# The output product three tiles behind, the last head's outputs turned from SBUF, and w_out's low parts shared by GpSimd and VectorE

### Which function is being tuned?

```python
def diff_attention(h, w_in, q_g, k_g, lq1, lk1, lq2, lk2, sub_g, w_out, lambda_init):
    ...
        s = jnp.einsum('bqhmd,bshmd->bhmqs', qi, k).astype(f32) * scale
        s = jnp.where(mask, s, -jnp.inf)
        p = jax.nn.softmax(s, axis=-1)
        pd = (p[:, :, 0] - lam * p[:, :, 1]).astype(v.dtype)
        return jnp.einsum('bhqs,bshe->bqhe', pd, v)
    ...
    o = rms_norm(o, sub_g) * (1.0 - lambda_init)
    return o.reshape(B, S, H * A_V_DIM) @ w_out

def reference(x, ...):
    ...
        h = h + y
        u = rms_norm(h, norm2_g[i])
        h = h + jnp.square(jax.nn.relu(u @ mlp_w1[i])) @ mlp_w2[i]
```

### What was edited?

`OUT0` goes from 4 to 3, so that step `j` of the last head holds the product of tile `j - 3`, and one tile fewer is left for the tail. The last head's 128 columns are no longer stored and loaded for any tile: `pe_turn_o` turns them from `o_sum` in SBUF, where it did so for the last two tiles alone, and the first load of `o` and `x` is issued in step 1. VectorE makes the low parts of `w_out`'s rows 1, 3, 5 and 7 in steps 1 and 2, GpSimd the other four; ScalarE makes the last two high parts in step 2, behind the first turned tile. The places in which the MLP's factors are staged follow.

```diff
--- before.py
+++ after.py
@@ -32,7 +32,7 @@
 MASKED = -1e30
 US = 4
 BIG = 8
-OUT0 = 4
+OUT0 = 3
 
 
 
@@ -191,9 +191,9 @@
     for t in range(NT):
         if t < 3:
             group = (0, 1, 8, 9, 10)
-        elif t < 7:
+        elif t < 8:
             group = (0, 1, 2, 3)
-        elif t < NT - OUT0:
+        elif t < 12:
             group = (0, 1, 2, 3, 4, 5)
         elif t < NT - 2:
             group = (6, 7, 0, 1, 2, 3, 4, 5)
@@ -681,7 +681,9 @@
     def dve_output(dve, a):
         par = a % 2
         dve.wait_ge(o_low_set, a + 1)
-        if a >= 2:
+        if a >= ALL - NT + 2:
+            dve.wait_ge(o_turned, 2 * ((a - 2) % NT) + 2)
+        elif a >= 2:
             dve.wait_ge(o_stored[par], 16 * (a // 2))
         dve.scalar_tensor_tensor(o_sum[:, par, :], o_acc[:, 0:HD], rz[:, par, 0:1], o_tmp[:, par, :],
                                  ALU.mult, ALU.add).then_inc(o_summed, 1)
@@ -747,8 +749,8 @@
             sp.wait_ge(o_turned, 2 * t)
         else:
             sp.wait_ge(p_turned, groups_through(ALL - 2))
-        a = ALL - NT + t if t < NT - 2 else ALL - 2 * NT + t
-        cols = slice(0, D if t < NT - 2 else D - HD)
+        a = ALL - 2 * NT + t
+        cols = slice(0, D - HD)
         sp.wait_ge(o_stored[a % 2], 16 * (a // 2 + 1))
         sp.dma_start(o_row(t)[:, cols], o_dram[t * P:(t + 1) * P, cols])\
           .then_inc(o_last_loaded if t == NT - 1 else o_loaded, 16)
@@ -780,7 +782,7 @@
             for c in range(HALF):
                 kt = n * HALF + c
                 rows = o_row(t)[:, kt * P:(kt + 1) * P]
-                if t >= NT - 2 and kt == KT - 1:
+                if kt == KT - 1:
                     pe.wait_ge(o_normed, ALL - NT + t + 1)
                     rows = o_sum[:, t % 2, :]
                 last = pe.transpose(turn[:, slot_of("o", t, n), c * P:(c + 1) * P], rows, ident[:, :])
@@ -1022,13 +1024,15 @@
             t = output_tile(h, j)
             if t >= 1:
                 store_h(sp, t - 1)
-            if t >= -1:
+            if h == H - 1 and j == 1:
+                load_o(sp, 0)
+                load_x(sp, 0)
+            if t >= 0:
                 load_o(sp, t + 1)
-            if t >= -1:
                 load_x(sp, t + 1)
             if t >= 1:
                 store_u2(sp, t - 1)
-            if a >= 2:
+            if 2 <= a < ALL - NT + 2:
                 store_output(sp, a - 2)
 
         for t in range(NT - OUT0, NT):
@@ -1060,7 +1064,7 @@
         for n in range(5, NP):
             mlp.load_u(sp, 0, n)
         for par in range(2):
-            sp.wait_ge(o_stored[par], 16 * (ALL // 2 - 1))
+            sp.wait_ge(o_stored[par], 16 * (ALL - NT) // 2)
 
     def gpsimd(pool):
         pool.memset(ident[:, :], 0.0).then_inc(ident_set, 1)
@@ -1104,9 +1108,10 @@
                 low_v(pool, n)
             if j:
                 pool_output(pool, a - 1)
-            if h == H - 1 and j <= 3:
+            if h == H - 1 and j <= 2:
                 low_w_out(pool, 2 * j)
-                low_w_out(pool, 2 * j + 1)
+            if h == H - 1 and j == 2:
+                low_w_out(pool, 6)
             if output_tile(h, j) >= 0:
                 pool_factor_h(pool, output_tile(h, j))
 
@@ -1224,11 +1229,14 @@
             if a:
                 act_output_low(act, a - 1)
                 act_square_output(act, a - 1)
-            if h == H - 1 and 1 <= j <= 3:
+            if h == H - 1 and 1 <= j <= 2:
                 high_w_out(act, 2 * j)
                 high_w_out(act, 2 * j + 1)
             if t >= -1:
                 act_turned_o(act, t + 1)
+            if t == -1:
+                high_w_out(act, 6)
+                high_w_out(act, 7)
             if t >= 0:
                 act_square_h(act, t)
 
@@ -1375,11 +1383,14 @@
                 dve_turned_qk(dve, n - 1)
 
         def small_step(a, n, nb):
-            t = output_tile(*split(a))
+            h, j = split(a)
+            t = output_tile(h, j)
             dve_max(dve, a, 0, 0)
             dve_max(dve, a, 1, 0)
             for g in range(nb):
                 dve_turned_p(dve, a - 1, g)
+            if h == H - 1 and j == 1:
+                low_w_out(dve, 1)
             if t >= 0:
                 dve_residual(dve, t, 0)
             if t >= 1:
@@ -1395,8 +1406,14 @@
                 dve_turned_qk(dve, n - 1)
             if a:
                 dve_output(dve, a - 1)
+            if h == H - 1 and j == 1:
+                low_w_out(dve, 3)
+            if t == -1:
+                low_w_out(dve, 5)
             if t >= -1:
                 dve_turned_o(dve, t + 1)
+            if t == -1:
+                low_w_out(dve, 7)
             if t >= 0:
                 dve_norm_u2(dve, t)
 
```

### What does the profiler show before the change?

One profiled execution on the slowest core, in us unless ns is written; L12 is line 12 of the kernel. 1 busy time (PEld: TensorE's weight loads), 2 busy tenths in 40 slices (PEclk: granted clock), 3 DMA queues, 4 the chain that ended last, 5 costly groups with the idle time before them and its releaser, 6 DMA issues.

```text
span 2805.2 us, 42849 instructions
## 1 busy us (share of the span) xinstructions
PE 2724.4 (97%) x14784; PEld 2373.0 (85%) x14784; DVE 1897.3 (68%) x2726; ACT 1500.1 (53%) x2987; POOL 1076.3 (38%) x956
## 2 busy tenths in 40 slices
PE   7999999999999999979999999999999999999999
PEld 7998989989898999967887788888888888888887
DVE  6777787777778787775776666555555555666655
ACT  5666666666666666664554444444444444344443
POOL 5633424243433424331000354444343444444443
PEclk9999999999999999989999999999999999999999
DMA  8742424243242423223455996666667976666663
GB/s 263 263 146 84 163 97 152 95 147 116 95 153 85 162 97 128 98 87 140 154 184 182 352 371 239 236 237 254 269 244 280 361 282 234 234 233 238 236 236 131
DMA packets 181808, 544.09 MB, mean 194 GB/s; under 512 B 14736, under 2 KB 88208, under 8 KB 136592
## 3 DMA queue, kind: packets, MB, share of 16 engines
q1 hardware_dynamic: 180016, 541.25, 52.9%
q10 hardware_dynamic: 1632, 0.79, 0.1%
HBM read 470.81 MB, written 71.17 MB: 193 GB/s over the span
## 4 chain that ended last, share of the span: by engine, by line
PE 82%; issue 7%; DVE 5%; ACT 3%; DMA 2%; POOL 1%; SPq 0%; ACTq 0%; POOLq 0%; DVEq 0%
PE banks L2163 21%; PE banks L2139 21%; PE banks L421 17%; PE banks L666 5%; PE banks L563 4%; PE banks L565 4%; PE banks L638 4%; PE banks L825 2%; PE banks L668 2%; PE banks L513 2%; DVE mx L582 1%; ACT p_all L605 1%; DMA u<-u_factors 1%; DVE p_all L627 1%; ACT pt_hi L647 1%
## 5 line engine op out<-in xcount | busy, mean ns | idle before, releaser
L2139 PE MATMUL banks<-u,w 128*128 128x512 f32 x2688 | 614.6, 390 | 3.6 <-issue 2.1
L421 PE MATMUL banks<-w_hi,u_ring 128*128 128x384 f32 x2048 | 590.4, 348 | 12.1 <-DVE u_ring L1315 4.0
L2139 PEld LDWEIGHTS banks<-u,w 128*128 128x128 f32 x2688 | 505.4, 188 | 109.8 <-issue 3.7
L2163 PE MATMUL banks<-w,a_hi 128*128 128x512 f32 x1792 | 551.9, 389 | 1.6 <-issue 1.1
L1905 POOL TENSOR_TENSOR w<-w_raw,w 128x1024 fp32r<-128x1024 f32 x96 | 245.2, 2568 | 553.2 <-ACT w L1954 278.2
L605 ACT ACTIVATE p_all<-banks,bias 128x1024 f32<-128x1024 f32 (+7 forms) x384 | 331.7, 866 | 182.9 <-DVE bias L585 116.3
L2163 PEld LDWEIGHTS banks<-w,a_hi 128*128 128x128 f32 x1792 | 336.3, 188 | 72.1 <-issue 2.4
L421 PEld LDWEIGHTS banks<-w_hi,u_ring 128*128 128x128 f32 x2048 | 376.5, 189 | 17.4 <-issue 11.4
L2163 PE MATMUL banks<-w,a_lo 128*128 128x512 f32 x896 | 348.6, 389 | 0.0
L451 POOL TENSOR_TENSOR qk_rs<-qk_var,minus_half 128x4 f32<-128x4 f32 x128 | 129.5, 1011 | 564.7 <-DVE qk_var L445 564.7
L421 PE MATMUL banks<-w_lo,u_ring 128*128 128x384 f32 x1024 | 344.9, 337 | 0.0
(11 more groups left out here) (151 smaller groups left out, 4730.1 us busy)
## 6 DMA issues: line engine op xcount, KB each, us to landing
u<-u_factors SPq DMA_DIRECT2D x224, 1024.0 KB, 9.4
u_ring<-u_scratch SPq DMA_DIRECT2D x112, 1024.0 KB, 5.2
w_raw<-in_mlp_w SPq DMA_DIRECT2D x128, 512.0 KB, 6.7
u_scratch<-u_ring SPq DMA_DIRECT2D x16, 1024.0 KB, 4.9
u_factors<-q_hi SPq DMA_DIRECT2D x23, 512.0 KB, 4.3
u_factors<-q_lo SPq DMA_DIRECT2D x23, 512.0 KB, 4.4
w_raw<-in_a_w_in SPq DMA_DIRECT2D x90, 128.0 KB, 4.6
p_all<-in_x SPq DMA_DIRECT2D x16, 512.0 KB, 5.7
```

The lines of the kernel that those rows point to most:

```text
L421: last = pe.matmul(proj[:, 0:3 * HD], u[:, part, kt, :], w[:, kt, :], start=(kt == 0 and part == 0 and w is w_hi), stop=(kt == KT - 1 and ...
L2139: last = pe.matmul(banks[:, UP_BANKS[p] + f, :], w[:, 2 * k2 + k, f * P:(f + 1) * P], u[:, :, part, k, :], start=(STARTS[p] and k2 == 0 an ...
L2163: last = pe.matmul(banks[:, DOWN_BANKS[p] + t, :], a[:, p % 2, f, t * P:(t + 1) * P], b[:, f, :], start=(STARTS[p] and f == 0 and a is a_h ...
```

### What were the times without the change?

| what | value |
|---|---|
| median of three runs | 2809.66 us |
| the profiled execution | 2807.01 us, span 2805.2 us |
| TensorE busy | 2724.4 us, 97% |
| VectorE busy | 1897.3 us, 68% |
| ScalarE busy | 1500.1 us, 53% |
| GpSimd busy | 1076.3 us, 38% |
| TensorE busy, 40 slices | 7999999999999999979999999999999999999999 (tenths) |
| chain that ended last | TensorE 82%, issue 7%, VectorE 5% |

### What did the forecast say?

TensorE was taken to bound the kernel nearly everywhere, starving only where the last head begins. An earlier start (-2.5 us), work now behind it (+2 or so) and perhaps a microsecond of waits spared gave about 1 us less: 2808.5 us, between 2800 and 2815.

### Did it help?

About level: a run takes 0.28% more time than it did.

The kernel takes 2815.93 us (median of nine runs, 2812.67 to 2817.32) against 2807.44 us before in nine runs on the same chips; the three runs behind the median given earlier, 2809.66 us, are the first of these nine. The ratio is 1.0028, with a 95% interval of 1.0018 to 1.0039: some 8 us slower. The profiled execution took 2815.66 us.

A forecast was written before the change was run, and what follows sets the result against it.

The forecast's parts named there:

- The low parts of w_out are done by about 1268.5 us, 2.5 us earlier: Head of the last head: with VectorE sharing GpSimd's low parts, all end by about 1268.5 us, 2.5 us earlier.
- VectorE and GpSimd would take turns: First steps of the last head: VectorE stands still on SBUF operands while GpSimd runs, so the two partly take turns.
- What the earlier product gains is nearly used up by attention work that now follows it: Last head: step 4's scores and turn, 2.0 us at full clock, and a few value products now follow the first product.
- Turning from SBUF costs little: Turning the last head's columns from SBUF: little cost, as the turn's second half already waits for VectorE.
- A shorter tail may spare another microsecond of waits: Tail after attention, with one product fewer: may save another microsecond of waits.
- The strongest way to slower: the MLP's first loads crowd into a shorter tail, about 2816 us: Low parts hold up steps 1 and 2 in full and MLP loads crowd the tail: about 2816 us; slower 0.17.

### Why was the prediction wrong?

The forecast was 2808.5 us, at most 2815, with slower by over 0.2% at 17%. Measured were 2815.93 us.

The main cause of the slowdown: the MLP's first loads must wait until attention is done, because they land where the last head's keys, values and probabilities stood. The change makes one more output product inside attention, so attention's last value product comes 11.6 us later (1542.48 us instead of 1530.92), while the tail behind it, the output products that are left after attention, is one product shorter. Before, the loads were not held by attention at all: they started at 1536.42, behind another load. Now they start as soon as attention is done, at 1542.73, which is 6.3 us later. Everything in the single row of transfers that starts there (weights, row and factor stores, factor loads, some 310 to 400 GB/s) comes later with them, and the last factor load that TensorE waits for lets it go on 5.2 us later than before. Having stood 3.2 us for it, TensorE loses 2.7 us more at the lower clock. Together these are 7.9 of the 8.3 us of span. Two runs show it from both sides: the kernel before, with nothing but these loads held back by 8.7 us, took 2817.31 us; the changed kernel, with two of the factor loads issued ahead of attention's end, took 2809.12 us, 2.6 us above the kernel before, where the same move in the kernel before gained only 1 us. What is left of the loss there is known in part: most of it lies in one wait of TensorE that was still 2.84 us and in the lower clock behind it.

- *The low parts of w_out are done by about 1268.5 us, 2.5 us earlier.* Right: the first product started at 1267.98, 2.98 us earlier. Also right was that VectorE and GpSimd would take turns: four times VectorE's low part ended 1.08 to 1.09 us after GpSimd's (1254.43 and 1255.51, for one). The Trainium skill, "SBUF — State Buffer", section "SBUF: two separate sides", says that a VectorE operation with two SBUF inputs and a GpSimd operation that reads SBUF hold a shared port pair in turn, each for its whole instruction; the trace agrees, with these 1.09 us behind every GpSimd part.
- *What the earlier product gains is nearly used up by attention work that now follows it.* Right in size: of the 2.98 us there were 1.1 left when TensorE turned tile 14, at 1564.18 instead of 1565.29. That it was the attention work that used up the rest was not measured apart.
- *Turning from SBUF costs little.* Nothing speaks against it: the waits for the normed rows in the big steps that the timeline shows were 0.20 and 0.25 us. It was not run by itself.
- *A shorter tail may spare another microsecond of waits.* This is the step that failed, in sign and size. Up to the turn of tile 14 the sum held, with 1.1 us gained where some 0.5 were forecast; from there to the end, where another microsecond was to be spared, 9.4 us were lost. The sum followed TensorE's work to the end of the tail and took it that the end comes when that work is done. But in the kernel before, the chain of waits already ran through the row of transfers from 1545.79 us on, through 13.45 us of a store, and the MLP's first matmuls waited for factor loads. What fixed the time there was when that row could start and how many bytes were in it. From the start of the MLP's loads to TensorE's last output product there were 35.1 us before and 27.6 after: a shorter tail was less cover for the row, and not fewer waits.
- *The strongest way to slower: the MLP's first loads crowd into a shorter tail, about 2816 us.* This was the strongest of the ways to slower, which had 17% in all. Its second half, the loads and the shorter tail, is what happened; its first half, low parts that hold up steps 1 and 2, is not, as the product started earlier all the same. That the time came out at 2816 us is therefore luck in part: it was added up from two losses, and one of them did not occur. The forecast rests on no row from behind 1545 us; the chain of the kernel before, which runs through the transfers there, would have spoken for a higher chance.

The first explanation of the result was wrong as well. The largest new wait, 6.4 us of TensorE before the turn of tile 15, led to a staging place whose store had not landed. With another place that wait was 0.86 us and the kernel still took 2814.93 us: 6.31 us of waiting turned up at a later load. The store, the x load and the factor loads stand in one row. The Trainium skill, "DMA: Bandwidth & Descriptors", section "Queues, rings and completion order", says that SyncE's transfers use one row of rings, in which each DMA engine takes descriptors in order; the trace agrees as far as it goes: tile 13's rows took 14.97 us to land in the changed kernel, and 11.96 us with 2 MB less ahead of them.

### What carries over to other kernels?

Work moved forward past a barrier does not shorten what starts at the barrier: before a step is pulled into an earlier phase, look up which loads wait for that phase to end, what else holds them now (here another load, by 5.5 us), and whether what is left behind them still covers those loads. Read the chain of waits over the seam between two phases, and not only over the phase that is changed; where it runs through one row of transfers, count its start and its bytes as a price like any engine's. And when a wait is large, ask whether it is the cause or only the first place at which a late transfer is noticed: take it away, and see whether it comes back further down.

### What was not expected of the hardware?

A wait of TensorE for one load cost more than half its own length again: behind 3.24 us of standing, 24 matmuls took 8.44 us, at a granted clock of 0.66 in that window, where behind 0.84 us the same 24 took 5.74 at 1.00. The other traces agree: behind 2.84 us (the changed kernel with the early loads) they took 7.33, behind 2.36 us (the changed kernel with another staging place) 7.32, and behind 3.07 us (the kernel before with the loads held back) 8.47. No run changed the wait and nothing else, so that the wait is what lowered the clock is read from this order of things and not shown apart.
